# Running sums of the decays spread to all partitions through device memory, in a hybrid attention, state-space and expert block

### What does this kernel compute?

```python
def segsum_exp(a_cs):
    l = a_cs.shape[-1]
    diff = a_cs[..., :, None] - a_cs[..., None, :]
    mask = jnp.tril(jnp.ones((l, l), dtype=bool))
    return jnp.exp(jnp.where(mask, diff, -jnp.inf))

def ssd_chunked(x, dt, a, bm, cm):
    ...
    adt = (dt * a).reshape(b, c, CHUNK, g, e).transpose(0, 3, 4, 1, 2)
    a_cs = jnp.cumsum(adt, axis=-1)
    lmat = segsum_exp(a_cs)
    cb = jnp.einsum('bclgn,bcsgn->bgcls', cc, bc)
    y_diag = jnp.einsum('bgcls,bgecls,bcsgep->bclgep', cb, lmat, xdt)
    ...
    return (y_diag + y_off).reshape(b, length, h, p).astype(x.dtype)
```

### What does the change do?

The running sums are also made as rows: two products of `adt` (128 x 32) with the triangle give, for each head, its 128 sums of a chunk along the free axis. ScalarE copies them to SBUF and writes them to a tensor in device memory. SyncE reads each group's 8 x 256 sums back onto all 128 partitions (1 MB in SBUF) into one of two buffers, one in the arena and one in `hrow`, whose own load moves behind the last use. The 64 spreading products and their waits go; `decay_args` reads SBUF in place of PSUM.

```diff
+    sums_dram = nc.dram_tensor("decay_sums", (GROUPS, GH * SEQ), F32, kind="Internal")
...
+    sums_bc = [carve(GH * SEQ), hrow.rearrange("p t d -> p (t d)")]
+    acs_rows = carve(SEQ)
...
+            def load_sums(g):
+
+                sp.dma_start(sums_bc[g % 2], sums_dram[g:g + 1, :].partition_broadcast(P)).then_inc(sums_in[g % 2], 16)
+
             for n, name in enumerate(BLOCKS):
+                if name == "QI":
+                    sp.wait_ge(sums_out, 16)
+                    load_sums(0)
+                    load_sums(1)
+                if name in ("K0", "K1"):
+                    g = 2 + int(name[1])
+                    sp.wait_ge(arg_ok, 4 * g - 4)
+                    load_sums(g)
...
-                if name == "Z0":
+                if name == "Q0":
+                    sp.wait_ge(arg_ok, 4 * GROUPS)
                     sp.dma_start(hrow, x[0].rearrange("(t p) d -> p t d", p=P)).then_inc(hrow_in, 16)
...
                     for t in range(3):
                         n = P if t < 2 else N_META
                         pe.matmul(bank(0)[:, 32 * t:32 * t + 32], tri_le[0:n, :], adt[0:n, t, :], start=True, stop=True)
-                        mm = pe.matmul(bank(0)[:, 96 + 32 * t:128 + 32 * t], ones[0:n, :], adt[0:n, t, :], start=True, stop=True)
+                        pe.matmul(bank(0)[:, 96 + 32 * t:128 + 32 * t], ones[0:n, :], adt[0:n, t, :], start=True, stop=True)
+                    for t in range(RT):
+                        mm = pe.matmul(bank(0)[0:32, 192 + P * t:192 + P * t + P], adt[:, t, :], tri_le, start=True, stop=True)
                     mm.then_inc(acs_ps, 1)
-
-            def abc(g, t, hf):
-
-                n = 4 * g + 2 * t + hf
-                if n >= 2:
-                    pe.wait_ge(arg_ok, n - 1)
-                for q in range(4):
-                    h = GH * g + 4 * hf + q
-                    mm = pe.matmul(bank(4 + hf)[:, P * q:P * q + P], adt[:, t, h:h + 1].broadcast_to([P, P]), tri_le,
-                                   start=True, stop=True)
-                mm.then_inc(abc_ps, 1)
...
-                abc(g, 0, 0)
-                abc(g, 0, 1)
...
                 y_diag(g, 0)
-                abc(g, 1, 0)
-                abc(g, 1, 1)
...
                     copy(acs.rearrange("p a b -> p (a b)"), bank(0)[:, 0:192]).then_inc(dt_act, 1)
+                    copy(acs_rows[0:32, :], bank(0)[0:32, 192:192 + SEQ]).then_inc(rows_ok, 1)
+                    act_e.wait_ge(rows_ok, 1)
+                    act_e.dma_start(sums_dram.rearrange("g (h c) -> (g h) c", h=GH), acs_rows[0:32, :]).then_inc(sums_out, 16)
...
             def decay_args(g, t):
+                dve.wait_ge(sums_in[g % 2], 16 * (g // 2 + 1))
                 for hf in range(2):
                     n = 4 * g + 2 * t + hf
-                    dve.wait_ge(abc_ps, n + 1)
                     if n >= 2:
                         dve.wait_ge(yd_ps, 2 * g + t)
                     for q in range(4):
                         h = GH * g + 4 * hf + q
-                        i = V.tensor_scalar(argm[:, hf, P * q:P * q + P], bank(4 + hf)[:, P * q:P * q + P], acs[:, t, h:h + 1], 0.0,
+                        at = SEQ * (4 * hf + q) + P * t
+                        i = V.tensor_scalar(argm[:, hf, P * q:P * q + P], sums_bc[g % 2][:, at:at + P], acs[:, t, h:h + 1], 0.0,
                                             ALU.subtract, ALU.min)
                     i.then_inc(arg_ok, 1)
```

More of the change, by code:

```diff
@@ L284, in build @@
     hrow_in, x0_in = sem("hrow_in"), sem("x0_in")
+    sums_in = [sem(f"sums_in{i}") for i in range(2)]
     slot_in = [sem(f"slot_in{i}") for i in range(RING)]
@@ L293, in build @@
     xrow_ps, xrow_ok, bcb_ps, brow_ok, cbm_ok = sem("xrow_ps"), sem("xrow_ok"), sem("bcb_ps"), sem("brow_ok"), sem("cbm_ok")
-    abc_ps, arg_ok, exp_ok, decay_ok = sem("abc_ps"), sem("arg_ok"), sem("exp_ok"), sem("decay_ok")
+    rows_ok, sums_out, arg_ok, exp_ok, decay_ok = sem("rows_ok"), sem("sums_out"), sem("arg_ok"), sem("exp_ok"), sem("decay_ok")
     pool_x = sem("pool_x")
```

### Where does the old version spend its time?

How to read it: one execution, slowest core, us unless ns; L and a number is a source line. 1 busy time by engine, 2 the same in 40 slices (tenths; PEclk the granted TensorE clock), 3 DMA queues, 4 the chain that set the end, 5 groups by cost and what they waited for, 6 DMA issues and landing times.

```text
span 1490.6 us, 14988 instructions
## 1 busy us (share of the span) xinstructions
PE 1400.5 (94%) x6084; PEld 596.6 (40%) x6084; DVE 366.4 (25%) x881; ACT 224.3 (15%) x455; POOL 51.5 (3%) x37
## 2 busy tenths in 40 slices
PE   7999999998999999999999999999999999999997
PEld 6885654444444453333333333333333333333332
DVE  5656662403410131121121111112111211111111
ACT  2113331123320020010010011001000100100111
POOL 1403110000000000000000000000000000000000
PEclk9999999999999999999999999999999999999999
DMA  9432122063318547999999999999999999999993
GB/s 361 190 141 86 57 91 79 1 282 113 114 64 324 197 169 306 428 434 434 427 434 434 427 434 434 427 434 434 426 434 433 427 434 433 427 434 430 426 397 143
DMA packets 22609, 469.51 MB, mean 315 GB/s; under 512 B 3696, under 2 KB 3824, under 8 KB 5264
## 3 DMA queue, kind: packets, MB, share of 16 engines
q1 hardware_dynamic: 22576, 469.05, 75.0%
HBM read 467.99 MB, written 1.05 MB: 315 GB/s over the span
## 4 chain that ended last, share of the span: by engine, by line
PE 60%; DMA 31%; DVE 4%; POOL 2%; ACT 1%; issue 1%; SPq 0%; POOLq 0%; DVEq 0%; ACTq 0%
DMA weights<-in_w_gate_up_dram 31%; PE ps L930 20%; PE ps L636 7%; PE ps L521 6%; PE ps L954 5%; PE ps L716 4%; PE ps L724 4%; PE ps L555 2%; PE ps L495 2%; PE ps L829 2%; PE ps L807 2%; PE ps L964 1%; PE ps L564 1%; ACT hnT L1019 1%; POOL arena L480 1%
## 5 line engine op out<-in xcount | busy, mean ns | idle before, releaser
L930 PE MATMUL ps<-weights,hnT 128*64 128x512 f32 x2000 | 440.6, 595 | 21.2 <-DMA weights<-in_w_gate_up_dram 21.2
L930 PEld LDWEIGHTS ps<-weights,hnT 128*64 128x64 f32 x2000 | 139.3, 137 | 317.8 <-issue 277.7
L954 PE MATMUL ps<-weights,hnT 128*64 128x512 f32 x1016 | 225.1, 596 | 7.7 <-ACT hnT L1019 7.7
L1019 ACT ACTIVATE hnT<-ps 128x512 f32<-128x512 f32 (+1 forms) x96 | 50.5, 526 | 803.5 <-PE ps L495 573.3
L1606 DVE TENSOR_SCALAR ssmT<-ps 128x512 f32<-128x512 f32 x32 | 22.1, 692 | 525.5 <-PE ps L930 525.5
L954 PEld LDWEIGHTS ps<-weights,hnT 128*64 128x64 f32 x1016 | 70.1, 137 | 142.6 <-issue 126.8
L636 PE MATMUL ps<-weights,hnT 128*128 128x512 f32 x224 | 98.0, 594 | 1.6 <-issue 1.6
L521 PE MATMUL ps<-hnT,weights 128*128 128x272 f32 x352 | 81.4, 393 | 0.0
L521 PEld LDWEIGHTS ps<-hnT,weights 128*128 128x128 f32 x352 | 66.8, 190 | 13.7 <-issue 0.2
L964 PE MATMUL ps<-hnT 64*128 64x512 f32 x256 | 63.6, 615 | 8.8 <-ACT hnT L1019 8.8
L495 PE MATMUL ps<-const,ssmT 128*128 128x128 f32 x320 | 49.2, 284 | 21.7 <-DVE ssmT L1613 21.0
(11 more groups left out here) (210 smaller groups left out, 961.8 us busy)
## 6 DMA issues: line engine op xcount, KB each, us to landing
weights<-in_w_gate_up_dram SPq DMA_DIRECT2D x57, 4096.0 KB, 20.2
weights<-in_w_down_dram SPq DMA_DIRECT2D x30, 4096.0 KB, 20.2
weights<-in_w_blocks_dram SPq DMA_DIRECT2D x28, 2048.0 KB, 8.6
weights<-in_w_gate_up_dram SPq DMA_DIRECT2D x4, 3072.0 KB, 13.0
weights<-in_w_gate_up_dram SPq DMA_DIRECT2D x5, 2048.0 KB, 7.3
arena<-in_w_gate_up_dram SPq DMA_DIRECT2D x5, 1024.0 KB, 13.3
weights<-in_w_down_dram SPq DMA_DIRECT2D x2, 2048.0 KB, 9.2
weights<-in_w_down_dram SPq DMA_DIRECT2D x1, 3072.0 KB, 11.2
```

What stands on the lines that cost most here:

```text
L930: mm = pe.matmul(bank(4 + b)[64 * a:64 * a + 64, :], xe[:, 2 * (k % 4) + k // 4, :], w[:, FF * b + 512 * a:FF * b + 512 * a + 512], start= ...
L954: mm = pe.matmul(bank(7)[64 * c:64 * c + 64, :], actT[:, P * j + SLOTS * a:P * j + SLOTS * a + SLOTS], pair[kk % 2][:, 512 * c:512 * c + 5 ...
L1019: return nc.scalar.activation(o, i, ACT.Copy)
```

### What were the times without the change?

| | us |
|---|---|
| median of 3 runs | 1494.49 |
| lowest and highest | 1491.28, 1498.03 |
| the profiled execution's own time | 1492.38 |
| its span | 1490.6 |
| PE busy in the span | 1400.5 (94%) |
| DVE busy | 366.4 (25%) |
| ACT busy | 224.3 (15%) |
| POOL busy | 51.5 (3%) |

### What happened to the run time?

Change in run time: -0.44%.

| | us |
|---|---|
| changed kernel, median of 10 runs | 1487.85 (1485.71 to 1491.23) |
| kernel before, median of 10 runs | 1496.19 (1491.28 to 1498.03) |
| ratio, with its 95% interval | 0.9956 (0.9944 to 0.9967) |
| profiled execution of the changed kernel, and its span | 1488.63, 1486.8 |

What follows compares the result with a forecast made beforehand. In the groups, the prediction took the chain through VectorE's decay arguments, not the matmuls alone, to end the waits. Terms: -5.8 + 2.7 + 0.3 = -2.8 us, giving 1491.5 us, range 1488 to 1496.

Steps and rivals of the forecast that it cites:

- VectorE starts sooner and reads faster, 1.45 us a group, 5.8 us in all; TensorE has then no other work that late: Chunk 1 of each group: arguments start behind the diagonal products, 0.95 us saved, and SBUF reads save 0.5 us; 5.8 us in all.
- arguments out of SBUF beside GpSimd stretch GpSimd, 2.7 us lost: Chunk 0 of each group: VectorE's SBUF arguments stretch one or two more GpSimd scaled copies, 0.45 to 0.9 us a group.
- two more products in the convolution, 0.3 us: In the convolution, the two products added by the change cost about 0.3 us.
- the products of chunk 0 are free: Chunk 0 of each group: removing its spreading products only frees TensorE time that waits on other engines anyway; no gain counted.
- the loads land in time: Spread loads, 1 MB each: first issued about 92 us, needed at 112.5 us, should fit; the others have 30 us or more.
- handed on to the end: After the groups: the 2.8 us gain reaches the kernel's end, because expert weights are loaded as TensorE frees buffers.

### Why the prediction had the direction right and the size too small

The forecast was 3 us faster than the 1494.49 us measured before, 1491.5 us with a range of 1488 to 1496. The changed kernel took 1487.85 us, 8.3 us under the median of the kernel before of the same comparison (1496.19 us), at a ratio of 0.9956 (0.9944 to 0.9967): just under the low end of that range.

**The main cause of the gain.** It is the 32 spreading products of chunk 1, which stood between the diagonal products and the second z projection of each group. Between these two points the kernel before spent 5.80, 5.79, 5.79 and 5.80 us, the changed one 4.42, 4.42, 4.42 and 4.77 us: 5.15 of the 5.53 us by which the four groups became shorter. They set the end of both waits there: VectorE's arguments waited for the first half of them, and TensorE itself came to the projection only behind all of them. With these products put back on TensorE, read by nobody, the ratio to the kernel before was 0.9994 (0.9979 to 1.0008): nothing measurable was left of the gain. With the other 32 put back in the same way, those of chunk 0, it stayed at 0.9971 (0.9954 to 0.9988), and where the clock was at its full level every chunk 1 was as short as in the changed kernel.

**Step "VectorE starts sooner and reads faster, 1.45 us a group, 5.8 us in all; TensorE has then no other work that late": right for the changed kernel, with half of the mechanism missing.** The first argument starts 2.11 us behind the start of the diagonal products and not 2.99, 0.88 us sooner where 0.95 us had been forecast, and the eight arguments went from 2.16 to 1.66 us, the 0.5 us that had been estimated. Together that is the 1.37 to 1.38 us by which chunk 1 became shorter in groups 0 to 2, and TensorE is indeed idle for 0.65 us before the projection there. What the step does not say is that TensorE was nearly as late: in the kernel before, diagonal products, spreading products and two products with the state kept it busy until 0.23 us before the projection. With the spreading products unused in its queue, and VectorE as early and as fast as in the changed kernel, the projection started 5.39 us behind the diagonal products, 0.40 us sooner than before; 0.97 us more came only when the products left the queue. So the sum came out because the change relieves both engines at once. In group 3 the gain was 1.03 us, not 1.37: there the first argument starts 0.35 us later behind the diagonal products than in the other groups (2.46 us), in both profiles of the changed kernel. What holds it is open; the one wait that the profile shows had ended at 203.99 us, and the argument started at 204.39 us.

**Step "arguments out of SBUF beside GpSimd stretch GpSimd, 2.7 us lost": this is the step that failed.** There is contention, more than forecast, but VectorE is the one that waits. GpSimd's operations stayed at 1.03 to 1.06 us (1.12 us the first of group 0, 1.04 before); the eight arguments took 5.66 us in group 0 and 6.46 us in the other three, against 1.66 us alone. They moved the products with CB (`decay_times_cb`), which had stretched two of GpSimd's operations to 1.49 us, behind GpSimd's work, so that GpSimd became shorter (6.1 in place of 6.9 us) by about as much as VectorE became late. Chunk 0 went from 8.10 to 7.33 us in group 0 and from 8.1 to 8.2 us in the others: 0.4 us gained in all where 2.7 us were to be lost. That the two nearly cancel is luck: nothing in the kernel ties one to the other. With chunk 0 taken from PSUM again, chunk 0 of groups 1 and 2 became 0.1 us shorter, not 0.7. With the same arguments computed where GpSimd is idle they took 1.66 to 1.87 us, which shows GpSimd to be what stretches them. What that placement cost elsewhere made the kernel slower (1499.38 us in its one execution).

**Step "two more products in the convolution, 0.3 us": too small to see.** The convolution ended between 106.79 and 108.76 us in six profiles of kernels with these two products and at 107.78 and 108.53 us in two without.

**Steps "the products of chunk 0 are free" and "the loads land in time": right.** The first load was issued at 94.0 us, no load took over 12.0 us, and the first argument starts at 113.0 us.

**Step "handed on to the end": right, and the medians say more than the change does.** The groups take 109.76 us in both profiles of the changed kernel, against 115.29 and 118.38 us before. Eight executions of each kernel at a mean granted clock of 0.994 to 0.995 are 5.9 us apart (1492.18 and 1486.28 us), those at 0.995 alone 6.4 us. The medians are 8.3 us apart. More than half of the other executions of the kernel before ran at 0.990 or 0.991 (17 of 31, 1497.22 us), of the changed kernel three of 16 at 0.988. No profile of any of these 17 is kept, but a second profile of the kernel before, at 0.994, shows one such drop: TensorE was at a granted clock of 0.59, part of the time at the lower of its two levels (1.2 in place of 2.4 GHz), from 120 to 128 us, right behind a wait of 1.66 us for GpSimd. The same wait in its first profile was followed by no drop. Drops at that place were also seen in variants in which that wait was 0.9 to 1.0 us. The counts hint that the change makes drops rarer: with chunk 0 taken from PSUM again, which brings a wait of 1.67 us back, 8 of 10 executions ran at 0.990 or less, and with unused products alone, at 0.9 to 1.0 us, 5 of 17 at 0.991 or less. They do not show it, as no run isolates that wait.

So the forecast is 5.8 us less 2.7 us less 0.3 us, 2.8 us, and about 5.5 to 6.4 us came at an equal clock: the term for GpSimd was the error. The rest of the 8.3 us goes with the lower clock of most executions of the kernel before, which the forecast had no term for.

### What carries over to other kernels?

Before work is taken off a queue, add up from the rows what both engines have to do between the two events that matter: here TensorE and VectorE each filled the 5.8 us to within 0.4 us, and relieving VectorE alone gained 0.4 us. When an operand moves from PSUM to SBUF, look for GpSimd beside it: short VectorE operations can end up waiting for one long GpSimd operation each, so put the duration of GpSimd's operations, not a share of them, into the sum. And where two kernels differ by less than half a per cent, compare executions of the same granted clock, and stages of the profile, before a median is explained.

### What did the runs show of the hardware?

- Eight VectorE operations of 0.2 us out of SBUF took 5.66 to 6.46 us beside GpSimd operations of 1.03 us, one at most 1.08 us, and cost GpSimd at most 0.08 us (its first operation of group 0, 1.12 in place of 1.04 us). VectorE's operations with two SBUF inputs (128x512, 0.64 us each alone) slowed both: two took 2.83 us, and GpSimd's went from 1.04 to 1.49 us. The Trainium skill, "SBUF — State Buffer", section "Who interferes with whom", says that the order of issue decides who blocks; in the rows with the one-input form GpSimd's operation starts first each time (139.58 and 139.65, 140.60 and 140.64, 141.60 and 141.64 us).
- The granted clock of TensorE can drop in one execution and not in the next at the same place in the program: 0.59 against 1.00 from 120 to 128 us in two profiles of the kernel before, which made sixteen short matmul instructions take 3.68 in place of 2.00 us.
- Reading one row of 8 KB back onto 128 partitions, 1 MB in all, landed in a median of 7.3 to 8.1 us (4.2 to 12.0 us over the four loads), as long as the 2 MB weight blocks did (8.1 us).
